# One-hot operands moved from VectorE to ScalarE, row steps moved into the one-hot stage, four gate products moved into the sample units

## What was changed

Four of the first part's sixteen `z_ga` products are computed among the four sample units of the scan and kept, after their sigmoid, in `outT`. In the one-hot stage ScalarE writes the plain one-hot (a negated absolute difference is turned into 1 where it is zero by `Relu(1 - 4 * |difference|)`), VectorE keeps only the one-hot times gate, three operand buffers take the place of two, and VectorE does three row steps per sixteen tokens, not two. The five row steps behind the last head are split into one while ScalarE does its exponential and four after the weights of the slots are laid.

```diff
-HOT, SLOT_ROWS = PH, PH + 2048
+ZA_IN_S5 = 4
+HOT, SLOT_ROWS = (PH, PH + 1024, PH + 2816), PH + 2048
-AFTER_HOTS = AFTER_LATE + 32
+AFTER_HOTS = AFTER_LATE + 48
 def after_hot(b):
-    return AFTER_LATE + 2 * b + 2
+    return AFTER_LATE + 3 * b + 3
...
     # TensorE, scan of the first part
                     for unit in range(NB):
                         if unit == 1:
                             s5_in(2, NS)
+                        main16(hT[0])
                         s5_out(unit, NS)
...
     # TensorE, mixer
-                for m in range(8):
+                for i in range(8):
+                    rest = p == 0 and 2 * i >= ZA_IN_S5
+                    if rest:
+                        main16(hT[p])
                     if p == 0:
-                        main16(hT[p])
                         ada()
+                    if rest:
                         main16(hT[p])
                     main8(yaT[p])
...
     # TensorE, one_hots(q)
                 pe.wait_ge(s["onehot_ready"], q + 1)
+                pe.wait_ge(s["plain_ready"], q + 1)
...
     # ScalarE, behind the scan of the first part
+            for m in range(ZA_IN_S5):
+                read(outT[0][:, m, :], ACT.Sigmoid)
...
     # ScalarE, one-hot stage (gates_out(q): the copy and store of before, for one q)
+            act.wait_ge(s["slot_rows_in"], 1)
+            for q in range(TP // 4):
+                if q >= 3:
+                    act.wait_ge(s["g_made"], q - 2)
+                plain = hot[q % 3][0]
+                for j in range(4):
+                    n = 4 * q + j
+                    own.did(fn(plain[:, j, :], lane, ACT.Abs, scale=-1.0, bias=slot_rows[:, 1, n:n + 1]))
+                if q >= 2:
+                    gates_out(q - 2)
+                own.settle()
+                fn(plain, plain, ACT.Relu, scale=-4.0, bias=lane[:, 1:2]).then_inc(s["plain_ready"], 1)
+            for q in range(TP // 4 - 2, TP // 4):
+                gates_out(q)
...
     # VectorE, second part
             for hd in range(HEADS):
                 head(hd, 1)
-                steps(AFTER_OUT + 5 * hd + 5)
+                if hd < HEADS - 1:
+                    steps(AFTER_OUT + 5 * hd + 5)
...
             dve.sem_inc(s["late_ready"], 1)
+            steps(AFTER_LATE - 4)
             dve.wait_ge(s["late_exp"], 1)
...
             dve.sem_inc(s["slots_laid"], 1)
+            steps(AFTER_LATE)
             X, Z = take()
...
             for q in range(TP // 4):
-                if q >= 2:
-                    dve.wait_ge(s["g_made"], q - 1)
-                did(tt(hot[q % 2][0], bc(lane, 1, 4), bc(slot_rows[:, 1, 4 * q:4 * q + 4], 2, 128), ALU.is_equal))
+                if q >= 3:
+                    dve.wait_ge(s["g_made"], q - 2)
                 for j in range(4):
                     n = 4 * q + j
-                    did(ts(hot[q % 2][1][:, j, :], lane, slot_rows[:, 0, n:n + 1], slot_rows[:, 2, n:n + 1],
+                    did(ts(hot[q % 3][1][:, j, :], lane, slot_rows[:, 0, n:n + 1], slot_rows[:, 2, n:n + 1],
                            ALU.is_equal, ALU.mult))
```

More of the change, by code:

```diff
@@ L117 @@
 onehot_ready g_made g_read h_read gate_done sum_read dense_done buf_used act_ready gelu_ready acc_ready fin_in
-fin_sum fin_row fin_out rows_made fold_read block_made block_read za_in""".split()
+fin_sum fin_row fin_out rows_made fold_read block_made block_read za_in slot_rows_in plain_ready""".split()
 class Count:
@@ L325, in layer @@
         own_sum = V(OWN_SUM, D)
-        hot = [(V3(HOT + 1024 * j, 4, 128), V3(HOT + 1024 * j + 512, 4, 128)) for j in range(2)]
+        hot = [(V3(at, 4, 128), V3(at + 512, 4, 128)) for at in HOT]
         slot_rows = V3(SLOT_ROWS, 3, TP)
@@ L418, in _ @@
                         whole(w_in, KD + m)
+                if p == 0:
+                    for m in range(ZA_IN_S5):
+                        whole(w_in, KD + m)
                 for m in range(4):
@@ L436, in _ @@
                 for i in range(8):
+                    rest = p == 0 and 2 * i >= ZA_IN_S5
+                    if rest:
+                        whole(w_in, KD + 2 * i)
                     if p == 0:
-                        whole(w_in, KD + 2 * i)
                         whole(w_ada, SC2 + 8 + i)
+                    if rest:
                         whole(w_in, KD + 2 * i + 1)
@@ L941, in one_hots @@
                 for i in range(4):
-                    last = mm(GATE[q % 4][:, 128 * i:128 * i + 128], hot[q % 2][0][:, i, :], hot[q % 2][1][:, i, :],
+                    last = mm(GATE[q % 4][:, 128 * i:128 * i + 128], hot[q % 3][0][:, i, :], hot[q % 3][1][:, i, :],
                               start=True, stop=True)
@@ L1123, in mixer @@
                 for i in range(8):
-                    if p == 0:
+                    rest = p == 0 and 2 * i >= ZA_IN_S5
+                    if rest:
                         if i > 1:
@@ L1248, in _, with gates_out @@
             act.wait_ge(s["gt2_saved"], 32)
-            for b in range(16):
-                if b >= 2:
+            def gates_out(q):
+                b, i = q // 4, q % 4
+                if i == 0 and b >= 2:
                     act.wait_ge(g_stored[b % 2], 16 * (b // 2))
[L1252 to L1261, removed]
+                if q % 6 == 0:
+                    hidden(PER + 2 + q // 6)
+                act.wait_ge(s["g_made"], q + 1)
+                fn(gate_stage[b % 2].rearrange("p (c t j) -> p t c j", c=16, t=16)[:, 4 * i:4 * i + 4],
+                   GATE[q % 4].rearrange("p (t c j) -> p t c j", t=4, c=16), ACT.Copy).then_inc(s["g_read"], 1)
+                if i == 3:
+                    act.wait_ge(s["g_read"], 4 * b + 4)
+                    act.dma_start(gates[:, :, 16 * b:16 * b + 16, :].rearrange("c p t j -> p c (t j)"),
+                                  gate_stage[b % 2].rearrange("p (c w) -> p c w", c=16)).then_inc(g_stored[b % 2], 16)
+            act.wait_ge(s["slot_rows_in"], 1)
[12 more added lines that the diff above has]
+                gates_out(q)
             for m in range(PER + 13, 2 * PER):
@@ L1787, in mixer @@
                 for i in range(8):
-                    if p == 0:
+                    rest = p == 0 and 2 * i >= ZA_IN_S5
+                    if rest:
                         acc.step(2)
                     for j in range(2):
-                        gated(2 * i + j, j, sig(p, 2 * (i % 2) + j) if p == 0 else za_gate(2 * i + j))
+                        m = 2 * i + j
+                        gated(m, j, za_gate(m) if p == 1 else sig(p, 2 * (i % 2) + j) if rest else outT[0][:, m, :])
                     if p == 1:
@@ L1803, in keys_columns @@
                 signal("keys_laid")
-            acc.n = 2 + KD + KD
+            acc.n = 2 + KD + KD + ZA_IN_S5
             mixer(0)
@@ L2003, in _ @@
             pf.did(cp(slot_rows[:, 2, :], Z[:, 0:256]))
-            settle()
-            pf.settle()
+            signal("slot_rows_in")
             for q in range(TP // 4):
-                if q >= 2:
-                    dve.wait_ge(s["g_made"], q - 1)
-                did(tt(hot[q % 2][0], bc(lane, 1, 4), bc(slot_rows[:, 1, 4 * q:4 * q + 4], 2, 128), ALU.is_equal))
+                if q >= 3:
+                    dve.wait_ge(s["g_made"], q - 2)
                 for j in range(4):
                     n = 4 * q + j
-                    did(ts(hot[q % 2][1][:, j, :], lane, slot_rows[:, 0, n:n + 1], slot_rows[:, 2, n:n + 1],
+                    did(ts(hot[q % 3][1][:, j, :], lane, slot_rows[:, 0, n:n + 1], slot_rows[:, 2, n:n + 1],
                            ALU.is_equal, ALU.mult))
```

## What the kernel has to compute

```python
# mixer
h = rmsnorm(x) * (1 + sc1) + sh1
u_a, u_b, z_ga, z_gb = split(h @ w_in)            # 1024, 1024, 2048, 2048 columns
y_a = s5(u_a)                                     # state space scan, GELU, GLU
y_b = pool(u_b)
merged = sigmoid(z_ga) * (y_a @ p_a) + sigmoid(z_gb) * (y_b @ p_b)
x = x + gt1 * (merged @ w_o)
# retrieval: 8 heads choose 16 of 128*128 experts each
h2 = rmsnorm(x) * (1 + sc2) + sh2
expert, gate = top16(h2 @ w_q, keys)              # 128 (expert, gate) pairs per token
x = x + gt2 * sum_k gate[k] * gelu(h2 . u_tab[expert[k]]) * v_tab[expert[k]]
```

## The kernel as it stood

| what | value |
|---|---|
| time, median of 3 runs | 4015.51 us (4012.32 to 4016.28) |
| the profiled execution: time, span | 4009.65 us, 4007.9 us |
| TensorE matmul (PE) busy | 3695.4 us, 92% |
| VectorE (DVE) busy | 2499.8 us, 62% |
| ScalarE (ACT) busy | 301.7 us, 8% |
| moved by DMA | 1256.80 MB, mean 314 GB/s |

### One profiled run, no edit

One profiled execution on the slowest core, in us unless ns is written; L12 is line 12 of the kernel. 1 busy time (PEld: TensorE's weight loads), 2 busy tenths in 40 slices (PEclk: granted clock), 3 DMA queues, 4 the chain that ended last, 5 costly groups with the idle time before them and its releaser, 6 DMA issues.

```text
span 4007.9 us, 50946 instructions
## 1 busy us (share of the span) xinstructions
PE 3695.4 (92%) x21387; PEld 3119.8 (78%) x21387; DVE 2499.8 (62%) x4074; ACT 301.7 (8%) x767; POOL 748.7 (19%) x627
## 2 busy tenths in 40 slices
PE   6899799999997999999986789999999999999998
PEld 4677577777786888887875678888888888888887
DVE  3319930012389998776888857666666666666665
ACT  1010010011000001101001200000000000000000
POOL 1000000000000222232322223222223222222220
PEclk7899899999998999999998899999999999999999
DMA  9565345465354678997886989999999999999996
GB/s 329 213 250 190 138 151 189 168 253 210 128 197 147 256 279 331 420 378 289 322 325 242 309 314 421 421 421 421 421 419 417 421 421 393 421 421 421 421 401 252
DMA packets 207212, 1256.80 MB, mean 314 GB/s; under 512 B 20183, under 2 KB 56015, under 8 KB 56694
## 3 DMA queue, kind: packets, MB, share of 16 engines
q1 hardware_dynamic: 84631, 611.24, 39.4%
q0 software_dynamic: 85360, 613.98, 37.7%
q10 hardware_dynamic: 36992, 28.31, 2.2%
HBM read 1225.96 MB, written 27.85 MB: 313 GB/s over the span
## 4 chain that ended last, share of the span: by engine, by line
DMA 35%; PE 34%; DVE 25%; issue 5%; POOL 1%; ACT 0%; DVEq 0%; SPq 0%; ACTq 0%; POOLq 0%
DMA arena<-peer_v,arena 21%; PE banks L616 20%; DMA arena<-peer_u,arena 11%; PE banks L913 9%; DVE arena L1333 4%; DVE arena L1343 3%; PE banks L639 2%; PE banks L598 1%; DVE arena L1631 1%; DMA arena<-w_ada 1%; DVE arena L2012 1%; PE banks L942 1%; DMA arena<-x_rows 1%; DVE arena L1863 1%; DVE arena L1856 1%
## 5 line engine op out<-in xcount | busy, mean ns | idle before, releaser
L913 PE MATMUL banks<-arena 128*128 128x256 f32 x8192 | 1801.7, 382 | 65.3 <-DVE arena L2036 37.0
L913 PEld LDWEIGHTS banks<-arena 128*128 128x128 f32 x8192 | 1567.5, 192 | 291.8 <-issue 75.4
L616 PE MATMUL banks<-arena 128*128 128x256 f32 (+1 forms) x6432 | 1518.5, 396 | 14.0 <-DMA arena<-w_out 4.5
L616 PEld LDWEIGHTS banks<-arena 128*128 128x128 f32 x6432 | 1218.2, 191 | 277.0 <-issue 16.9
L1343 DVE SCALAR_TENSOR_TENSOR arena<-arena 128x2048 f32<-128x2048 f32 x285 | 670.1, 2351 | 386.7 <-DMA arena<-peer_v,arena 385.5
L1333 DVE SCALAR_TENSOR_TENSOR arena<-arena 128x2048 f32<-128x2048 f32 x288 | 654.0, 2292 | 170.1 <-DMA arena<-peer_u,arena 163.4
L546 POOL DMA_INDIRECT arena<-peer_u,arena x288 | 416.5, 1446 | 1837.0 <-DVE arena L1333 1167.1
L546 POOL DMA_INDIRECT arena<-peer_v,arena x288 | 307.0, 1066 | 838.9 <-DVE arena L1343 754.1
L1209 ACT ACTIVATE arena<-banks 128x256 f32<-128x256 f32 x128 | 48.8, 384 | 1421.6 <-PE banks L913 1421.6
L1007 ACT ACTIVATE arena<-banks 128x288 f32<-128x288 f32 (+1 forms) x160 | 63.7, 398 | 991.0 <-PE banks L616 952.4
L598 PE MATMUL banks<-arena 128*128 128x128 f32 (+4 forms) x413 | 73.9, 314 | 69.4 <-DVEq L2000 28.8
(11 more groups left out here) (275 smaller groups left out, 1605.7 us busy)
## 6 DMA issues: line engine op xcount, KB each, us to landing
arena<-peer_ut SPq DMA_DIRECT2D x128, 1024.0 KB, 9.3
arena<-peer_vd SPq DMA_DIRECT2D x128, 1024.0 KB, 9.1
arena<-w_ada SPq DMA_DIRECT2D x96, 1024.0 KB, 7.2
arena<-w_in SPq DMA_DIRECT2D x96, 1024.0 KB, 4.9
arena<-w_out SPq DMA_DIRECT2D x32, 1024.0 KB, 9.0
arena<-peer_wq SPq DMA_DIRECT2D x32, 1024.0 KB, 4.9
arena<-w_proj_b SPq DMA_DIRECT2D x16, 1024.0 KB, 6.7
arena<-w_proj_a SPq DMA_DIRECT2D x16, 1024.0 KB, 7.9
```

Source lines behind the costliest of these rows:

```text
L616: last = mm(out, w, src[:, b, :], start=k == 0, stop=k == len(blocks) - 1)
L913: last = mm(dense_out(m), slab16[j][:, k, :], rows[:, k, :], start=k == 0, stop=k == KD - 1)
```

## Forecast, written ahead of the run

TensorE was taken to bound the first mixer, VectorE the sample units and one-hot stage, and transfers, with TensorE close beneath, the stretch behind. Gains of 27 + 6 + 2 + 23 = 58 us gave 3957 us, range 3930 to 3984.

## Timing with the edit

Change in run time: -1.3%.

The kernel takes 3962.85 us (median of 4 executions, 3955.3 to 3963.89) against 4015.9 us before: ratio 0.9865, 95% interval 0.9848 to 0.9882. It is 53 us faster. The two profiled executions lie 45.8 us apart (spans of 3962.1 and 4007.9 us), since that of before, at 4009.65 us, lay 6 us under its median and that of after, at 3963.89 us, 1 us over.

The account below looks back on a forecast made before the run.

Parts of the forecast that it names:

- four terms: The gains forecast: 27 us from moved gate products, 6 from split row steps, 2 in the one-hot stage, 23 behind it.
- Gate products, forecast 27 us: First mixer and sample units: four products leave the mixer, 31 us, and lengthen the units by 3 to 5; net 27 gained.
- the stretch should grow by 3 to 5 us: Sample units: VectorE sets the pace and a unit is about as long as a product, so four products add 3 to 5 us.
- The split row steps, forecast 6 us: Between the last head and the one-hots: split row steps fill VectorE's idle time, some 6 us gained.
- all 9.4 us of VectorE's idle time: Between the last head and the one-hots: VectorE idles for 9.4 of 33 us, which the split row steps fill.
- The one-hot stage, forecast 2 us shorter: One-hot stage: VectorE loses 44.3 us of plain one-hots and gains 37 us of row steps; no more than 2 us gained.
- three near-limits together: One-hot stage: VectorE, transfers at about 370 GB/s and ScalarE at 155 us all near limiting; no more than 2 us gained.
- an estimate of 155 us: One-hot stage: ScalarE's copy, Relu and four Abs take 2.4 us per group, 155 us in all, plus waits.
- The dense stretch, forecast 23 us: Behind the one-hot stage: sixteen rows fewer save 16.8 MB, 40 us at 417 GB/s, but counted as 23 us.
- TensorE's own pace lies close beneath: Saturated stretch behind the one-hot stage: TensorE, busy for 1342 of 1394 us, limits the 40 us gain to 23.

## Afterwards

### Why the prediction was right, and where its terms were not

The kernel was forecast at 3957 us and took 3962.85. The direction and both sources of the gain held; of the four terms three were too high and one too low. That they cancelled, so that the total came within 6 us, is luck.

**The main cause.** Two things made the kernel faster, and each was measured alone. One is the third row step per sixteen tokens: with two steps and all else as changed, the kernel took 3982.0 us, 19 us more. Sixteen row steps, 16.8 MB of gathers, leave the dense stretch, where transfers run at 417 GB/s, and that stretch (from the last one-hot product to the end) falls from 1673 to 1635 us; in the one-hot stage, where the transfer engines had a share of 0.87, they cost 18 us. The other is the four gate products that went from a stretch where TensorE set the pace to one where it had been busy for a third of the time: with them put back the kernel took 3983.6 us, 21 us more. Together these are 40 of the 53 us. The exchange of engines and the third buffer brought nothing measurable with three steps: with plain one-hots on VectorE and two buffers the kernel took 3965.2 us, 2.3 us more than the changed one, with intervals that overlap. The remaining 13 us between 40 and 53 are not split: the reordered five steps (1.7 to 4.5 us of it in the traces), what ScalarE and the third buffer give where only two steps are done (3 us in the one-hot stage), and spread between executions.

**Gate products, forecast 27 us, 21 measured.** The step that failed was "the stretch should grow by 3 to 5 us". The mixer began 10.5 us later, 9.3 us of it from the sample units. A unit of VectorE is 7.1 us (scans at 492.3 and 499.4 us in the trace before), and TensorE's round of a product and the unit's output is 7.96 + 0.39 = 8.35 us, so TensorE became the limit, at 1.3 and 1.2 us in each of the last two rounds. I had taken equal length for no cost. That is the small part: the second round took 14.8 us in place of 6.7, since TensorE's program has more in it than the gate product. After two waits for VectorE of 0.6 and 1.2 us come 64 small products of 3.4 us, at a granted clock of 0.55, near the lower of its two levels, and then the gate product at 0.81, in 9.9 us; only then comes the unit's output. In two of the six profiled kernels with the moved products, all with the same program here, TensorE did not wait at this point; its clock was 1.00, the round took 10.3 us, and from the product ahead of the sample units to the mixer it was 47.9 us, against 53.1 in the changed kernel and 43.8 before. There the stretch grew by 4.1 us, as forecast; what the forecast lacked is the two waits and the lower clock behind them.

**The split row steps, forecast 6 us, about 3 measured.** From the second part's square root to the first one-hot product it is 286.3 us before and 281.8 to 284.6 in the six kernels with the split and the moved products. The step that failed was to count all 9.4 us of VectorE's idle time as lying between the last head and the one-hots. Before, only 3.5 us lay there (from 2106.7 to 2124.2 us, waits for a gather, for ScalarE's exponential and for TensorE), and that stretch became 3.1 us shorter. The other 5.9 us lay behind it: VectorE had written its first two groups of one-hots and stood until TensorE had finished a dense product (2124.2 to 2133.5 us). That wait is still there after, 7.1 us long. TensorE could not do this product beside the four steps: it waited 8.4 us for VectorE's copies of the slot rows, because the wait for the bank pair stands ahead of that product in its program.

**The one-hot stage, forecast 2 us shorter, 14 us longer measured.** The step that failed was to read "three near-limits together" as no change. VectorE's busy time did hardly change (175 to 172 us), but this is no longer what sets the stage: VectorE waits 39.6 us for one-hot products. With three row steps the stage is 211 to 220 us whether the compare runs on ScalarE (213), on VectorE with three buffers (217) or two (219.5), and whether ScalarE has 147 or 94 us of work (213 and 211). Nor is it TensorE's clock: that fell from 0.90 to 0.83 and the engine's work in the stage rose from 147 to 161 us, but with the compare on VectorE it was 150 us at 0.88 and the stage was 217 us. With two steps it is 195, with four 245. Its length follows the row steps. ScalarE's cost was rightly sized: Abs 390 ns, Relu 715 ns, copy 583 ns; ScalarE was busy for 147 us in the stage, all its work counted, for an estimate of 155 us. The Trainium skill (ScalarE: Activation LUTs, What ACT_TABLE_LOAD costs) gives 280 ns and 0.833 ns per element for an ACTIVATE with a pointer bias, which makes an estimated 387 ns for Abs and 707 ns for Relu here; the trace agrees.

What stays open is which of the remaining limits holds the stage with three steps. Transfers are the likeliest in the changed kernel, at a share of 0.98 with stores that landed in 12.8 us in place of 6.8, and VectorE itself where it has the compare, at 206 of 217 us. The stores land later the more gathers there are: 6.8 and 9.1 us with two row steps, 12.8 to 17.6 with three, 23.7 with four. Among the five kernels with three steps the stage is not longer where they land later. The Trainium skill (DMA: Bandwidth & Descriptors, Queues, rings and completion order) says that a DMA engine takes turns between its queues, a packet at a time, and that such a packet is several descriptors, so it need not be the packet that the profile counts. No run here shows the turns themselves.

**The dense stretch, forecast 23 us, 40 measured.** This was the largest error, and it covered the others: with the one-hot stage 25 us were forecast for the two and 26 measured. The step that failed was "TensorE's own pace lies close beneath". In the saturated part TensorE was busy for 1342 of 1394 us, which left 52 us, more than the 40 of the bytes; the two numbers had said so, and nothing in them asked for the cut. With two steps the stretch is 1673 us, with three 1635, with four 1604: the full 38 for the first sixteen rows, 31 for the next. A cap shows only one move later, where TensorE is busy for 1579 of 1604 us; that it is TensorE's pace is argued from this number.

### What to carry to other kernels

Where transfers bind a late stage, bytes moved to an earlier one pay in full behind it, but the destination's cost has to be counted with it: here 38 us saved for 18 paid, and on the next move 31 for 32, with the earlier stage's transfer share at 0.98. Work taken off a busy engine is worth nothing by itself if a wait takes its place (with two row steps VectorE had 36 us less to do than before, its wait for TensorE rose from 21 to 55 us, and the stage became 3 us shorter); put that one part back to see what it gave. A product placed among another engine's units costs what its round exceeds their length, so compare the rounds and not the idle shares, and count in a round all that the engine does in it. Before idle time is counted as free to fill, look at where in the window it lies and what ended it.

### What the runs showed of the hardware that was not expected

In the one-hot stage, stores of 508-byte packets ran at 299 GB/s of their engines' own time where slabs reached 392 and gathers 368. That is part of why the stage showed a transfer share of 0.98 at 345 GB/s while the saturated part of the dense stretch moved 417 at 1.01. The rate in GB/s made the stage look as if it had a sixth to spare, and the share did not.
